# Value panels of the memory in the stream of split weights, matmuls at the head, the last tiles in pairs

**Profiler page.** One profiled execution on the slowest core, in us unless ns is written; L12 is line 12 of the kernel. 1 busy time (PEld: TensorE's weight loads), 2 busy tenths in 40 slices (PEclk: granted clock), 3 DMA queues, 4 the chain that ended last, 5 costly groups with the idle time before them and its releaser, 6 DMA issues.

```text
span 1037.0 us, 21649 instructions
## 1 busy us (share of the span) xinstructions
PE 1004.8 (97%) x8190; PEld 981.4 (95%) x8190; DVE 556.2 (54%) x1017; ACT 478.7 (46%) x720; POOL 773.6 (75%) x599
## 2 busy tenths in 40 slices
PE   7999999999999999999999999999999999999995
PEld 5899899999999999999899899999999999999995
DVE  4324996447644444732663664466646864444234
ACT  6244223447654444434466634443255465554441
POOL 3396767565989899998386946676539959999993
PEclk9999999999999999999999999999999999999998
DMA  9364434443556555566344123443216736655661
GB/s 345 113 187 121 141 102 123 123 135 93 181 173 201 165 179 170 161 182 184 127 154 140 42 82 122 132 134 123 82 62 189 221 100 201 192 187 181 176 181 55
DMA packets 48298, 154.62 MB, mean 149 GB/s; under 512 B 6028, under 2 KB 11156, under 8 KB 48232
## 3 DMA queue, kind: packets, MB, share of 16 engines
q1 hardware_dynamic: 46080, 151.31, 47.0%
q10 hardware_dynamic: 2152, 2.38, 0.7%
HBM read 151.57 MB, written 2.10 MB: 148 GB/s over the span
## 4 chain that ended last, share of the span: by engine, by line
PE 77%; DVE 10%; POOL 6%; ACT 3%; issue 3%; DMA 1%; SPq 0%; DVEq 0%; ACTq 0%; POOLq 0%
PE panel L1611 59%; POOL wlo L607 6%; PE panel L1658 3%; DVE q L1207 2%; DVE k L1208 2%; DVE s L1186 2%; PE panel L1706 1%; PE panel L1694 1%; PE aux L1962 1%; PE aux L1999 1%; PE aux L2010 1%; PE aux L1973 1%; PE aux L2039 1%; PE aux L2048 1%; PE aux L1666 1%
## 5 line engine op out<-in xcount | busy, mean ns | idle before, releaser
L607 POOL TENSOR_TENSOR wlo<-raw,whi 128x512 fp32r<-128x512 f32 x552 | 744.7, 1380 | 240.3 <-ACT whi L698 217.8
L1611 PE MATMUL panel<-xh,whi 128*128 128x256 f32 (+1 forms) x1440 | 418.2, 290 | 3.9 <-POOL wlo L607 2.0
L1611 PE MATMUL panel<-xh,wlo 128*128 128x256 f32 (+1 forms) x1440 | 409.4, 284 | 0.0
L1611 PE MATMUL panel<-xl,whi 128*128 128x256 f32 (+1 forms) x1440 | 408.6, 284 | 0.0
L698 ACT ACTIVATE whi<-raw 128x1024 fp32r<-128x1024 f32 x276 | 289.6, 1053 | 199.2 <-PE panel L1611 170.6
L1611 PEld LDWEIGHTS panel<-xh,whi 128*128 128x128 f32 x1440 | 271.8, 189 | 6.5 <-issue 5.5
L1611 PEld LDWEIGHTS panel<-xh,wlo 128*128 128x128 f32 x1440 | 271.7, 189 | 0.0
L1611 PEld LDWEIGHTS panel<-xl,whi 128*128 128x128 f32 x1440 | 271.1, 188 | 0.6
L1611 PE MATMUL panel<-hh,wlo 128*128 128x272 f32 (+1 forms) x352 | 100.4, 285 | 0.0
L1611 PE MATMUL panel<-hh,whi 128*128 128x272 f32 (+1 forms) x352 | 100.1, 284 | 0.0
L1611 PE MATMUL panel<-hl,whi 128*128 128x272 f32 (+1 forms) x352 | 99.9, 284 | 0.0
(11 more groups left out here) (312 smaller groups left out, 1587.4 us busy)
## 6 DMA issues: line engine op xcount, KB each, us to landing
raw<-in_panels SPq DMA_DIRECT2D x228, 512.0 KB, 3.5
raw<-in_down SPq DMA_DIRECT2D x32, 448.0 KB, 3.3
raw<-in_down SPq DMA_DIRECT2D x16, 512.0 KB, 3.5
memk<-in_mem_panels SPq DMA_DIRECT2D x4, 512.0 KB, 7.8
memv<-in_mem_panels SPq DMA_DIRECT2D x4, 512.0 KB, 13.5
memx<-in_mem SPq DMA_DIRECT2D x4, 256.0 KB, 5.5
h<-in_x SPq DMA_DIRECT2D x1, 1024.0 KB, 8.4
spill<-h ACTq DMA_DIRECT2D x1, 1024.0 KB, 6.7
```

The lines of the kernel that those rows point to most:

```text
L607: ins = nc.gpsimd.tensor_tensor(wlo[:, slot, half], raw[:, slot, half], whi[:, slot, half].bitcast(f32), ALU.subtract)
L1611: ins = M(bank[:, 0:w], wt[:, slot, P * t:P * t + P], x[:, kk, c0:c0 + w], start=first and m == 0 and n == 0, stop=last and m == len(pairs ...
```

**Starting point.**

- times of three runs: 1039.81, 1040.0, 1044.39 us; median 1040.0
- the profiled execution: 1038.81 us, span of its instructions 1037.0 us, mean granted TensorE clock 0.995
- busy in the span: PE 1004.8 us (97%), POOL 773.6, DVE 556.2, ACT 478.7
- chain that ended last: PE 77%, DVE 10%, POOL 6%, ACT 3%, issue 3%, DMA 1%
- the PE's three forms at line 1611: 418.2, 409.4 and 408.6 us, 1440 matmuls each

**Task.**

```python
m = rms_norm(mem, mem_norm_w[layer])
mkv = jnp.einsum('bmd,de->bme', m, w_mem_kv[layer])
mk, mv = jnp.split(mkv, 2, axis=-1)
```

```python
h = h + 0.5 * rmsnorm(swiglu(rmsnorm(h, n[4]), ffn2_wi[l], ffn2_wo[l]), n[5])
return h[:, N_META:]
```

**Patch.** Three edits. (1) The four value panels become panels 0 to 3 of the ring (`V_P`), and the input projection begins at panel 4; they are split by ACT and POOL like all others. DVE splits the scaled memory into `memgh` and `memgl`, two tiles at a time, and `mem_rows` multiplies in three passes. (2) POOL fills a tile with ones, and the PE does seven float32 matmuls on it before the first product; their result is not used. The two row sums move behind the third and the fourth key output. (3) At the end ACT squares each tile out of PSUM, DVE scales the tile by its gain and a half on its way out of PSUM, and after `rstd` works on two tiles at a time; SP stores four quarters.

```diff
-IN_P, WOUT_P, UP1_P = 0, 48, 64
+V_P, IN_P, WOUT_P, UP1_P = 0, 4, 52, 68
...
             sp.dma_start(mem_panel(2), a["mem_panels"][2]).then_inc(mem_weights[2], 16)
+            sp.dma_start(mem_panel(3), a["mem_panels"][3]).then_inc(mem_weights[3], 16)
             for r in range(RING):
                 sp.dma_start(raw[:, r, :], a["panels"][r]).then_inc(raw_ready[r], 16)
-                sp.dma_start(mem_panel(3 + r), a["mem_panels"][3 + r]).then_inc(mem_weights[3 + r], 16)
-            sp.dma_start(mem_panel(7), a["mem_panels"][7]).then_inc(mem_weights[7], 16)
...
-            for half in range(2):
-
-                sp.wait_ge(h_ready, 8 * 3 + 4 * half + 4)
...
+            for m, (t, u) in enumerate(QUARTERS):
+
+                sp.wait_ge(h_ready, 8 * 3 + m + 1)
+                sp.dma_start(a["out"][:, t:u + 1, :], h[:, t:u + 1, META:LEN]).then_inc(stored, 16)
...
+            nc.gpsimd.memset(lnt[:, 0:ROWS], 1.0).then_inc(clock_tile, 1)
             ahead(IN_P)
...
-            ahead(IN_P - LEAD + 1)
+            ahead(V_P - LEAD + 1)
             act.wait_ge(eps_set, 1)
             pre_root(0)
+            ahead(V_P)
             act.wait_ge(rstd_ready, 1)
             post_root(1)
-            ahead(IN_P - LEAD + 2)
...
-            ahead(PANELS - 1)
             nc.scalar.preload_act_table_set(LN_EXP)
+            for i in range(KT):
+                ahead(DOWN2_P + 3 * i + 2)
+                out_wait(DOWN2_O + i)
+                A(sq[:, i, 0:ROWS], pb[(DOWN2_O + i) % 4][:, 0:ROWS], ACT.Square).then_inc(down_squared, 1)
             post_root(8)
...
+            for j in range(4):
+                two = slice(2 * j, 2 * j + 2)
+                dve.wait_ge(mem_gained, 2 * j + 2)
+                CP(memgh[:, two, :], memg[:, two, :]).then_inc(mem_high, 1)
+                dve.wait_ge(mem_high, j + 1)
+                TT(memgl[:, two, :], memg[:, two, :], memgh[:, two, :].bitcast(f32), ALU.subtract).then_inc(mem_low, 1)
+
             dve.wait_ge(vec_in, 16)
             add_squares(0)
...
-            for i in range(2):
+            for i in range(4):
                 mem_out(i)
...
-            take_in(DOWN2_O, 8)
-            combine(8, 40, 0.5)
+            for i in range(KT):
+                o = DOWN2_O + i
+                dve.wait_ge(down_squared, i + 1)
+                TS(tmp[:, i, 0:ROWS], pb[o % 4][:, 0:ROWS], vcol("gains", 40 + i), 0.5, ALU.mult, ALU.mult).then_inc(bank_free[o % 4], 1)
+                if 0 < i < KT - 1:
+                    ins = TT(sq[:, 0, 0:ROWS], sq[:, 0, 0:ROWS], sq[:, i, 0:ROWS], ALU.add)
...
+            dve.wait_ge(rstd_ready, 9)
...
+                    TT(tmp[:, t, 0:ROWS], tmp[:, t, 0:ROWS], bc(rstd[:, 0:ROWS], 1, 2), ALU.mult).then_inc(weighed, 1)
...
+                    TT(h[:, t, META:LEN], tmp[:, t, 0:ROWS], h[:, t, META:LEN], ALU.add).then_inc(h_ready, 1)
...
-                for n in range(2):
-                    pe.wait_ge(mem_weights[i + n], 16)
+                r = V_P + i - 4
+                pe.wait_ge(mem_low, 4)
+                pe.wait_ge(lo_ready, V_P + i - 4 + 2)
                 for rt in range(2):
                     o = MEM_O + i + rt
                     pe.wait_ge(bank_free[o % 4], o // 4)
                     for kk in range(KT):
-                        ins = M(pb[o % 4][:, 0:2 * P], memg[:, kk, P * rt:P * rt + P],
-                                memv[:, i - 4:i - 2, P * kk:P * kk + P], start=kk == 0, stop=kk == KT - 1)
+                        for n, (wt, x) in enumerate(((whi, memgh), (whi, memgl), (wlo, memgh))):
...
+            pe.wait_ge(clock_tile, 1)
+            aux_open(AUX[("stat", 0)])
+            for _ in range(7):
+                M(aux("stat", 0)[0][:, 0:ROWS], lnt[:, 0:P], lnt[:, 0:ROWS], start=True, stop=True)
             for i in range(4):
                 mem_output(i)
-                if i == 0:
+                if i == 2:
                     pe.wait_ge(ones_in, 16)
-                if i < 2:
-                    norm_stat(i)
+                if i >= 2:
+                    norm_stat(i - 2)
```

More of the change, by code:

```diff
@@ L18 @@
 ABREAST = 2
+QUARTERS = [(0, 1), (2, 3), (4, 5), (6, 7)]
 EPS = 1e-6
@@ L193, in passes @@
         out[MEM_O + i] = n
+        if i >= 4:
+            panel[V_P + i - 4] = n + (i % 2 == 0)
     for i in range(48):
@@ L303, in build @@
         memk3 = at("memk3", ar + 21504, [P, 1024])
-        memv = at("memv", ar + 17408, [P, 4, 1024])
+        memgh = at("memgh", ar + 2048, [P, KT, ROWS], f32r)
+        memgl = at("memgl", ar + 4096, [P, KT, ROWS], f32r)
         mixh = at("mixh", ar, [P, 16, ROWS], f32r)
@@ L417, in build @@
         wba_scaled = sem("wba_scaled")
+        down_squared = sem("down_squared")
         rstd_squared = sem("rstd_squared")
@@ L487, in build @@
         raw_ready = [sem(f"raw_ready{i}") for i in range(RING)]
-        mem_weights = [sem(f"mem_weights{i}") for i in range(MEMS)]
+        mem_weights = [sem(f"mem_weights{i}") for i in range(4)]
+        mem_high = sem("mem_high")
+        mem_low = sem("mem_low")
+        clock_tile = sem("clock_tile")
         mem_gained = sem("mem_gained")
@@ L590, in _ @@
             down(1, DOWN2_P)
-            for half in range(2):
-                sp.wait_ge(h_ready, 8 * 3 + 4 * half + 4)
-                sp.dma_start(a["out"][:, 4 * half:4 * half + 4, :], h[:, 4 * half:4 * half + 4, META:LEN]).then_inc(stored, 16)
-            sp.wait_ge(stored, 32)
+            for m, (t, u) in enumerate(QUARTERS):
+                sp.wait_ge(h_ready, 8 * 3 + m + 1)
+                sp.dma_start(a["out"][:, t:u + 1, :], h[:, t:u + 1, META:LEN]).then_inc(stored, 16)
+            sp.wait_ge(stored, 16 * len(QUARTERS))
         @block.gpsimd
@@ L1120, in _ @@
                 TT(xl[:, kk, 0:ROWS], tmp[:, kk, 0:ROWS], xh[:, kk, 0:ROWS].bitcast(f32), ALU.subtract).then_inc(split_low, 1)
-            for i in range(2, 8):
+            for i in range(4, 8):
                 mem_out(i)
@@ L1568, in _ @@
             up_loop(1, UP2_O, ROWS)
-            take_in(DOWN2_O, 8)
-            combine(8, 40, 0.5)
+            for i in range(KT):
[4 more added lines that the diff above has]
+                    ins = TT(sq[:, 0, 0:ROWS], sq[:, 0, 0:ROWS], sq[:, i, 0:ROWS], ALU.add)
+                    if i == KT - 2:
+                        ins.then_inc(summed, 1)
+                    else:
+                        order(ins)
+            dve.wait_ge(rstd_ready, 9)
+            for m in range(len(QUARTERS) + 1):
+                if m < len(QUARTERS):
+                    t = slice(QUARTERS[m][0], QUARTERS[m][1] + 1)
+                    TT(tmp[:, t, 0:ROWS], tmp[:, t, 0:ROWS], bc(rstd[:, 0:ROWS], 1, 2), ALU.mult).then_inc(weighed, 1)
+                if m:
+                    t = slice(QUARTERS[m - 1][0], QUARTERS[m - 1][1] + 1)
+                    dve.wait_ge(weighed, 16 + m)
+                    TT(h[:, t, META:LEN], tmp[:, t, 0:ROWS], h[:, t, META:LEN], ALU.add).then_inc(h_ready, 1)
         @block.tensor
@@ L1594, in norm_stat @@
                         keep_clock(spare[0], 3)
-                    pe.wait_ge(last_squared, n // 2 - 1)
+                    if n == 8:
+                        pe.wait_ge(down_squared, KT)
+                    else:
+                        pe.wait_ge(last_squared, n // 2 - 1)
                     ins = M(bank[:, 0:W[n]], ones[:], y[:, KT - 1, 0:W[n]], start=False, stop=True)
@@ L1705, in mem_rows @@
                     for kk in range(KT):
-                        ins = M(pb[o % 4][:, 0:2 * P], memg[:, kk, P * rt:P * rt + P],
-                                memv[:, i - 4:i - 2, P * kk:P * kk + P], start=kk == 0, stop=kk == KT - 1)
+                        for n, (wt, x) in enumerate(((whi, memgh), (whi, memgl), (wlo, memgh))):
+                            ins = M(pb[o % 4][:, 0:2 * P], x[:, kk, P * rt:P * rt + P], wt[:, r:r + 2, P * kk:P * kk + P],
+                                    start=kk == 0 and n == 0, stop=kk == KT - 1 and n == 2)
                     ins.then_inc(passed, 1)
+            pe.wait_ge(clock_tile, 1)
+            aux_open(AUX[("stat", 0)])
+            for _ in range(7):
+                M(aux("stat", 0)[0][:, 0:ROWS], lnt[:, 0:P], lnt[:, 0:ROWS], start=True, stop=True)
             for i in range(4):
                 mem_output(i)
-                if i == 0:
+                if i == 2:
                     pe.wait_ge(ones_in, 16)
-                if i < 2:
-                    norm_stat(i)
+                if i >= 2:
+                    norm_stat(i - 2)
             mem_rows(4)
@@ L2177 @@
     w_out = np.stack([w_out[i, :, half] for i, half in W_OUT])
-    panels = np.concatenate([pack(p, KT) for p in (hf, gk, gq, hq, xq, gate, gv, hi)]
+    mem_panels = pack(x["w_mem_kv"], KT)
+    panels = np.concatenate([mem_panels[4:]] + [pack(p, KT) for p in (hf, gk, gq, hq, xq, gate, gv, hi)]
                             + [w_out, up(x["ffn1_wi_2"]), np.stack(mixer), pack(x["w_out_2"], KT), up(x["ffn2_wi_2"])])
@@ L2192 @@
```

(2 more changed lines are left out.)

2 lines of the change are left out of this document (1 added, 1 removed).

**After the run.** The edit saved 0.65% of the run time.

The changed kernel takes **1035.0 us** in the median of 13 runs (1029.81 to 1038.74), the kernel before beside it on the same chip 1041.44 us (1038.0 to 1044.39, 13 runs): ratio **0.9935**, 95% interval 0.992 to 0.9951, so 6.4 us faster. I had forecast 1033.3 us in a range of 1031.0 to 1036.8, and 6.7 us of gain. The profiled execution of the changed kernel took 1032.53 us, its span is 1030.7; before they were 1038.81 and 1037.0.

The account below looks back on a forecast made before the run. The PE, busy for 97% of the span, was taken as the bound. Head 4.7 us and tail 2.0 make 6.7, the middle nothing: 1040.0 - 6.7 = 1033.3 us, range 1031.0 to 1036.8.

Parts of the forecast that it names:

- Ones: Head: matmuls on ones make the first key product fast, over at 10.5 us; rival that they fail: 1035.2 us, chance 0.06.
- The move of the row sums: Head: PE's 1.17 us wait for the row sum's squares goes, one of about 0.5 for key panel 2 comes.
- Key panel 2: Head: its transfer lands at 14.5 us, and the second key product waits for it, running 14.5 to 18.0.
- the wait of 0.8 for POOL: Head: PE comes to the values at 22.8 us and waits until POOL has split the second value panel, 23.6.
- Values: Head: value products in three passes take 11.3 us in the place of 14.0, after POOL's split of the panels.
- x and the first input panel's split: Head: x is ready at 33.9 us, PE asks at 35.0; the panel's split ends at 36.2, PE asks at 38.6.
- POOL and DVE in each other's way: Rival, head: port sharing slows all four value panels to 3.57 us each; total 1036.5 us, chance 0.14.
- The clock falls: Rival, head: waiting for POOL halves the PE's clock for values and low-rank product, 14.9 us more: 1048.2 us, chance 0.05.
- Tail: After the last product: shorter ACT and DVE steps and a smaller last store save 2.0 us (0.8 to 2.1).
- half a burst: Tail: the last store moves 256 KB in the place of 512, saving half the 1.4 us burst, 0.7.
- ACT's squares: Last product: squares cost ACT 0.48 us eight times, hidden by POOL's lead; counted as nothing, up to 3.8 without cover.

Follow-up runs that it names:

- e5: The changed kernel without the seven matmuls on ones: 1035.48 us, ratio 0.9938 to the kernel before.
- e9: The kernel before with only the row sums moved behind the third and fourth key product and all four key outputs scaled ahead of x: 1039.89 us, ratio 0.9992.
- e10: e7 without the seven matmuls on ones: 1033.3 us, ratio 0.9948 to the kernel before.
- e3: The kernel before with POOL's memset and the seven matmuls on ones alone: 1042.9 us, ratio 1.0028, slower.
- e4: e3 with the row sums behind the third and fourth key output, all four scaled ahead of x, values still plain float32: 1038.57 us, ratio 0.9969.
- e7: The changed kernel with key panel 2 and the first value panel queued ahead of x and that value panel rounded earlier: 1032.11 us, ratio 0.9925.
- e6: The changed kernel with two final stores of 512 KB in the place of four of 256: 1035.08 us, ratio 0.9942.
- e1: The kernel before with the third edit alone (ACT's squares, DVE's pairs, four stores): 1037.85 us, ratio 0.9976.
- e8: e3 with nine more matmuls on ones between the first key product and the first row sum: 1039.82 us, ratio 1.0.
- e2: The changed kernel with the old tail, so the first two edits alone: 1037.12 us, ratio 0.996.

**Why the prediction held, and where it did not.**

- **Forecast and sum.** 6.7 us forecast; the traces show 6.03 in head and tail, the times 6.4. The forecast time is 1.7 below the median, of which 1.4 is that the kernel before ran at 1041.44 in the comparison and not at 1040.0. The range and the sign held.
- **Ones: right that they raise the clock, wrong that it matters here.** The product was fast, though over only at 11.3 (10.5 forecast): the ones ended at 7.1, and ACT's last scaled tile came at 10.5, since the memory landed 0.45 later. I had priced their failure at 1.9 us, taking 0.416 a record for the whole first product. e5 shows 0: the clock rises on the way through it without them, and the wait for POOL takes the rest.
- **The move of the row sums was the term I undersold.** I booked it as a wait of 1.17 us that goes and one of 0.5 that comes. e9 shows 2.67 us, because it also lets the three products run as one stretch: an early end of the first product now counts, where before it would have gone in the wait for the squares. How much that is differs with the rise of the clock in each execution. The last matmul of the first product began at 12.57 before, and at 11.31, 11.99 and 12.28 in e9, e5 and e10, which have no ones; the values began at 25.86 before and at 23.19, 23.68 and 23.98 there. So the move is worth 1.9 to 2.7 us, and e3 shows that without it the ones cost 2.7.
- **Key panel 2: mis-sized by 0.6, at the cost of slack alone.** I took 14.5 for its landing; it was issued at 5.91 and took 9.20, so 15.11. Product 2, row sum and product 3 follow without a gap, and the PE came to the values at 23.64 for 22.8. That used up most of the wait of 0.8 for POOL that I had counted there: POOL's second value panel was done at 23.81 for 23.6, and it is still the last that the values waited for. The first input panel's miss, 39.15 for 38.6, is made of the values' start, 23.91 for 23.6, and their length, about 0.3 each.
- **Values: right.** 11.75 us in the chain for 11.3, POOL's split 10.51 for 10.9. The rest of the head's chain, 3.56 us, was as forecast. In e4 to the changed kernel the three-pass values bring 1.0 of their 2.2 us, in e4 to e7 2.1: key panel 2 (there at 14.33 in e4, at 15.11 in the changed kernel) and POOL's split held the rest back.
- **x and the first input panel's split: right.** `xl` at 33.9 (33.9), the split over at 36.3 (36.2), each with more slack than I had counted.
- **POOL and DVE in each other's way: it did happen, beside the path.** Four steps on x took up to 1.51 us, as in the earlier trace rows, and one half panel of POOL's took 2.36 us in the place of 1.27: it came at 32.70, and DVE's run of subtractions lasted until 33.90. The four value panels largely escaped (2.63 each; the last three halves took 1.47 to 1.48 beside the steps on x). By the Trainium skill's rule that I had weighed ("SBUF — State Buffer", section "Who interferes with whom") one engine waits whole while the other holds the ports; the trace agrees in that half panel as far as it can tell: of the 2.36 us 1.20 lie before the end of DVE's run, and the 1.16 that are left are close to the 1.23 from one half's start to the next.
- **The clock falls: it did not here, but e3 shows that rival.** Of the waits in the head, those of up to 1.17 us left the clock up, that of 3.13 did not. In between the runs show no sharp point (the last section has a wait of 1.8 us that went either way).
- **Tail: 1.85 for 2.0.** Up to the row sum 0.51 less (0.43), the steps 4.9 us (5.0). The store is the mis-sized term: 0.33 us for the 0.7 that I took for half a burst. I had all quarters 1.24 us apart, so that none queues behind another; the last two are issued 0.6 apart, and the fourth queues behind the third.
- **ACT's squares: right to cost nothing.** No gap of the PE in the last product, POOL busy for 55.6 of 62.0 us there.

**What to carry to other kernels.**

Before warming the clock, look at what stands behind the first fast work: if it waits for as long as here in e3 (3.13 us), the clock can fall again, and the warm-up makes the kernel slower. Move the instruction that waits behind work that is ready; here that brought 1.9 to 2.7 us of the head's 4.2, without any warm-up. And take an edit in the head apart on the chip, singly and in pairs: the ones alone and the moved transfers alone brought nothing, both together 1 us.

**What the runs showed of the hardware.**

- **The clock's rise and fall move from execution to execution.** With the same start near 6.3 us and nothing ahead of it, the last matmul of the first key product began at 12.57 before, 11.99 in e5 and 11.31 in e9. Half-clock stretches between 578 and 607 us summed up to 3.4 us (before, changed, e5, e7), 6.8 (e3, e6, e10), 10.2 (e1, e8), 13.6 (e2) and 17 (e4, e9), though the work there is the same; half of each is lost, so spans of one profiled execution can mislead by several microseconds. The Trainium skill, "TensorE: Matmul & The Clock Gate", section "What's actually happening", says that the number of slow matmuls at a kernel's start varies from run to run; the first products above agree. Nor does the length of a wait alone decide: the PE stands for DVE for 1.77 to 1.80 us near 110 us in all twelve traces, and behind it the granted clock was half for 3.4 us in four (changed, e3, e7, e8) and stayed up in eight.
- **Small DVE steps can be stretched sevenfold while POOL splits back to back.** DVE in order of time, the changed kernel:

```profile
38.78 1.21 DVE L1144 TENSOR_TENSOR small<-small 128x4 f32<-128x4 f32 x1
40.02 1.22 DVE L1145 TENSOR_SCALAR small<-small 128x4 f32<-128x4 f32 x1
41.15 1.34 DVE L1146 TENSOR_SCALAR small<-small 128x4 f32<-128x4 f32 x1
```

  Steps of four columns took 0.16 to 0.17 us in the kernel before, where POOL stood still at that moment; here each takes about as long as one of POOL's halves, 1.27 us. It is so in all six traces in which POOL splits beside them (1.20 us and more), and in none of the six in which it stands still. It held nobody up here, since the PE had its input panels; no run has such steps on the path.
